# Expert units in another order, fixed and floating ones in turn

## The diff under test

The list of units gets another order; buffers, programs and the rows of each unit's output are untouched.

```
-UNITS = [("F", e) for e in range(32)] + [("f", j) for j in range(32)]
+UNITS = ([("F", e) for e in range(8)] + [x for j in range(24) for x in (("F", 8 + j), ("f", 31 - j))]
+         + [("f", j) for j in range(7, -1, -1)])
```

## The computation

```
def hier_moe(x, w_router_group, w_router_expert, w_gate, w_up, w_down):
    g_prob = softmax(xt @ w_router_group); g_top_p, g_top = top_k(g_prob, 1)       # 4 groups
    e_top_p, e_top = top_k(softmax(e_sel), 2)                                      # 2 of the group's 8 experts
    combine = sum(one_hot(expert_id, 32) * gates[..., None], axis=1)
    h = silu(einsum('nd,edf->nef', xt, w_gate)) * einsum('nd,edf->nef', xt, w_up)  # d 1024, f 256
    h = h * combine[..., None]
    y = einsum('nef,efd->nd', h, w_down)
x = layer_norm(alpha * x + mix); x = layer_norm(alpha * x + hier_moe(x))
```

## Where the time went without the edit

| what | value |
|---|---|
| median of 3 runs | 2076.36 us (2070.12 to 2077.73) |
| the profiled execution | 2067.37 us, span of its slowest core (core 6) 2065.9 us |
| spans of the 8 cores | 2047.5 to 2065.9 us |
| busy share of the span | PE 53%, DVE 40%, ACT 36%, POOL 29% |
| expert stage on core 6 | rows gathered from 1470 us on, last store landed at 1928 us |
| last stage on core 6 | 1928 to 2066 us |

### One profiled run, no edit

How to read it: one execution, slowest core, us unless ns; L and a number is a source line. 1 busy time by engine, 2 the same in 40 slices (tenths; PEclk the granted TensorE clock), 3 DMA queues, 4 the chain that set the end, 5 groups by cost and what they waited for, 6 DMA issues and landing times.

```text
span 2065.9 us, 31593 instructions; the slowest of 8 cores (2047.5 to 2065.9 us)
## 1 busy us (share of the span) xinstructions
PE 1098.0 (53%) x9969; PEld 712.2 (34%) x9969; DVE 824.6 (40%) x1862; ACT 741.7 (36%) x1562; POOL 594.9 (29%) x606
## 2 busy tenths in 40 slices
PE   0234145767566676656666645765266655658100
PEld 0213023545454554445454433543132222224000
DVE  1103444445555454445554334665312111112387
ACT  0121025454544545454544423432133222325333
POOL 3133442212222222212222222443411112224287
PEclk9855567777778777877777668986588888889655
DMA  7901259535454442436555314230599998873575
GB/s 104 130 2 41 82 95 111 71 43 72 62 72 63 59 67 41 62 45 70 62 63 62 4 31 116 77 77 24 189 318 319 327 321 275 271 255 114 163 230 180
DMA packets 98512, 246.40 MB, mean 119 GB/s; under 512 B 38077, under 2 KB 47336, under 8 KB 91536
## 3 DMA queue, kind: packets, MB, share of 16 engines
q0 software_dynamic: 52512, 124.73, 35.4%
q1 hardware_dynamic: 45840, 119.65, 19.1%
HBM read 283.66 MB, written 104.16 MB: 188 GB/s over the span
## 4 chain that ended last, share of the span: by engine, by line
PE 23%; DMA 23%; DVE 17%; issue 15%; ACT 13%; POOL 6%; DVEq 1%; POOLq 1%; ACTq 1%; SPq 0%; PEldq 0%
DMA y_buf<-ys 8%; DMA xg<-x1h,uflt 5%; DVE cb L1484 4%; PE pf L2500 3%; DMA rb<-y_buf,y_row 3%; DMA xbs<-x_s 2%; PE pb L1026 2%; DVE sm L1662 2%; ACT Pe L1464 2%; PE pf L2119 1%; DMA xg<-x1h,ufix 1%; PE pf L1142 1%; POOL tbl L2356 1%; DMA w_out_bf<-w_out 1%; PE pf L1095 1%
## 5 line engine op out<-in xcount | busy, mean ns | idle before, releaser
L1484 DVE SCALAR_TENSOR_TENSOR cb<-gT,cw,cb 128x256 f32<-128x256 f32 x288 | 165.7, 577 | 148.2 <-ACT cb L1297 127.3
L2603 DVE TENSOR_TENSOR hh<-pf,sg 128x256 bf16<-128x256 f32 x64 | 27.2, 425 | 249.7 <-ACT sg L2536 188.1
L1026 PE MATMUL pb<-xT,w_in_bf 128*128 128x256 bf16 x768 | 115.9, 302 | 15.5 <-ACT cb L1332 11.4
L1464 ACT ACTIVATE Pe<-pf,sm 128x256 bf16<-128x256 f32 x128 | 59.4, 469 | 174.1 <-DVE sm L1668 158.4
L1708 POOL TENSOR_TENSOR kbe<-knv,gt 128x512 bf16<-128x512 bf16 x16 | 16.6, 1039 | 352.2 <-ACT gT L1291 253.6
L2500 PE MATMUL pf<-wb,xTu 128*128 128x512 bf16 x304 | 97.5, 479 | 30.1 <-DMA wb<-w_pack 30.0
L2119 PE MATMUL pf<-w_out_bf,mixT 128*128 128x512 bf16 (+1 forms) x272 | 73.4, 432 | 65.8 <-ACT mv L2158 28.9
L2518 ACT COPY xTu<-pb 128x1024 bf16<-128x1024 bf16 x64 | 65.2, 1019 | 108.0 <-PE pb L2464 108.0
L2464 PE MATMUL pb<-idb,xg 128*128 128x128 bf16 x512 | 49.0, 247 | 75.2 <-DMA xg<-x1h,uflt 60.8
L2610 DVE COPY ys<-pf 128x512 f32<-128x512 f32 x64 | 43.9, 686 | 111.8 <-DMA y_buf<-ys 108.1
L1026 PEld LDWEIGHTS pb<-xT,w_in_bf 128*128 128x128 bf16 x768 | 75.8, 107 | 36.2 <-issue 20.1
(11 more groups left out here) (537 smaller groups left out, 3034.8 us busy)
## 6 DMA issues: line engine op xcount, KB each, us to landing
y_buf<-ys SPq DMA_DIRECT2D x64, 512.0 KB, 9.3
wb<-w_pack SPq DMA_DIRECT2D x18, 1536.0 KB, 24.3
mix_all<-w_pack SPq DMA_DIRECT2D x14, 1536.0 KB, 25.2
w_pack<-w_gate POOLq DMA_DIRECT2D x32, 512.0 KB, 21.3
w_pack<-w_up POOLq DMA_DIRECT2D x32, 512.0 KB, 23.2
w_pack<-w_down POOLq DMA_DIRECT2D x32, 512.0 KB, 25.6
xf<-x_p SPq DMA_DIRECT2D x16, 512.0 KB, 3.8
y_p<-ob SPq DMA_DIRECT2D x16, 512.0 KB, 3.2
```

What stands on the lines that cost most here:

```text
L1026: ins = t.matmul(W[c % 2][:, 0:ST], lhsT=k.w_in_bf[:, kc, 768 + c * 128:768 + (c + 1) * 128], rhs=xT[m % 2][:, kc, :], start=kc == 0, stop ...
L1464: a.activation(out=Pe[:, h, :], in_=bank[:, hh * 256:(hh + 1) * 256], func=AF.Exp, bias=sm[:, 1, h:h + 1], scale=0.125, accum_out=sm[:, 2, ...
L1484: v.scalar_tensor_tensor(out=cb[:, c, :], in0=gT[:, c, j:j + ST], scalar=k.cw[:, j, c:c + 1], in1=cb[:, c, :], op0=ALU.mult, op1=ALU.add). ...
```

## Measured

Change in run time: +2.6%.

The kernel got slower. The median is 2129.78 us (4 runs, 2125.78 to 2132.13) against 2073.93 us of the kernel before beside it (4 runs); the ratio is 1.0261, with a 95% interval of 1.0226 to 1.0296. The span of the profiled execution is 2128.0 us on core 6, against 2065.9 us. The last stage still takes 138 us on core 6 (1990 to 2128 us), so the loss lies in the expert stage. In some executions the cores of one die show a lower granted clock and take longer: ratios leave such slow runs out, and of the profile with empty pairs only, where cores 0 to 3 ran at 0.68, cores 4 to 7 are read.

The account below looks back on a forecast made before the run. Expert stage bound by full DMA (fixed units), row gathers (used floating) and engine work (empty): 32 x 7.3 + 18 x 8.0 + 14 x 4.1 = 435 us becomes 402, 33 less. Predicted 2043 us, 8 in 10 between 2018 and 2070.

Parts of the forecast that it names:

- What bounds the kernel before: Expert stage: 29 units take 212 us with DMA full, 20 wait on row gathers for 160, 15 empty ones take 62.
- the price of a pair of a fixed and a floating unit: Expert stage, new order: 9.3 us with an empty unit, 15.0 us with a used one against 15.3 before.
- the sum: Expert stage: 435 us before; after, 8 x 7.3 + 14 x 9.3 + 10 x 15.0 + 8 x 8.0 = 402 us.
- the 8.2 us of engine work in the prediction's pair: Pair of a fixed and an empty unit: 8.2 us of engine work beside 9.1 us of DMA, taken as 9.3.
- That the order as such would help: Expert stage: the new order of units, with no work removed or added, takes 33 us less; the last stage stays.
- The way to the slower side that the prediction named: Pairs: few loads in flight, row gathers compete with fixed loads; 100 us come back, about 2140 us; slower 0.09.
- The count of 18 used and 14 empty units on core 6: Expert stage: 14 floating units counted as empty, so 18 hold tokens, giving 14 empty pairs and 10 used pairs.

Follow-up runs that it names:

- the profile with empty pairs only: New order cut to 14 pairs of a fixed and an empty unit, the rest in old order, against the kernel before: median 2074.27 us, ratio 1.0032.

## Review

### Why the prediction was wrong

It said 2043 us, 33 us less, and gave slower a chance of 0.09; measured were 2129.78 us, 56 us more.

It said that fixed units in turn with floating ones, empty floating units first, would give the idle DMA engines the loads of the fixed units. What bounds the kernel before it read rightly in part: fixed units 7.3 us each at 318 GB/s, used floating ones (those that hold tokens) 8.0, empty ones 4.1 with the DMA engines a third busy. It also saw that the used floating units wait on a row gather that GpSimd issues behind a weight gather.

The step that failed is the price of a pair of a fixed and a floating unit. It took the larger of a pair's DMA time and its engine time and rounded up, 9.3 us with an empty unit and 15.0 us with a used one (with its own counts the sum is 402.6 us after, so 32 us less and not 33). That treats the pair as if loads and row gathers were free to start early. They weren't: on core 6 the pairs took about 12.2 and 21.0 us. With that core's 11 empty and 13 used pairs, 11 x (12.2 - 9.3) + 13 x (21.0 - 15.0) = 110 us were missed, against a stage that grew by 75 us where the sum, with these counts, says 27 less.

The main cause is the order in which GpSimd issues the gathers. Its program goes in order: it waits until the down-projection of a unit frees a weight buffer, issues the weight gather, and only then the row gather of the unit that needs its rows first. So each turn is: down-projection, weight gather, row gather landed behind 1.5 MB, transposes, projections, next down-projection. By the new order the unit with rows behind the weight gather is a fixed one, and SyncE starts another 1.5 MB for a fixed unit in the meantime. The rows landed 13.1 us after their issue in the median and not 9.0 as the floating rows had, and TensorE waited 177.2 us for them on core 6. In the old order only the used floating units ran in this turn; now the fixed ones of the pairs do too, which before ran on SyncE's queue with the DMA engines full. With each weight gather issued one step later, behind the next row gather, and nothing else changed, the new order took 1997.36 us instead of 2129.78, and a used pair on core 6 13.4 us instead of 20.4: that shows the cause. This edit does two things at once: the row gather no longer waits for the down-projection that frees a weight buffer, and it no longer stands behind the weight gather's 1.5 MB in GpSimd's queue. No run separates these two.

What the plain load adds was told apart. With the weights of the ten last paired fixed units left out, the fixed rows landed in 8.7 us and the kernel took 2094.73 us in one run. So the plain load beside the gather is worth 4.2 us per used pair, and the serial turn 16.8 us, with the DMA engines half idle. That turn alone is above the 15.0 us of the prediction. Part of it is TensorE's clock: behind a wait of 10 us it was 0.51 for 4 us, which made transposes and projections of one unit 1.9 us longer than those of the next at 1.00; the 8.2 us of engine work in the prediction's pair come from a stretch with a clock of 0.97. The Trainium skill's page "DMA: Bandwidth & Descriptors", section "Issuing engines are not separate DMA queues", says that transfers of all issuing engines run on the same 16 DMA engines and interleave; 13.1 against 8.7 us agrees with it.

That the order as such would help holds under a condition that the kernel didn't meet and the prediction didn't name. With the later weight gather in both, the old order takes 2021.22 us and the new one 1997.36, 24 us less where 33 had been forecast.

The way to the slower side that the prediction named, row gathers that compete with full fixed loads, did occur. It was priced at 6 us for 17 pairs, which gave about 2140 us, close to the measured time, but it was given a low chance. Its mechanism is half of what happened: the fixed load beside the gather is 4.2 us of a used pair, most of the 5.7 us by which such a pair is longer than its two units apart (21.0 against 15.3). It costs that only where the row gather is issued late: with the weight gathers one step later and every fixed load in place, TensorE waited 0.4 us for fixed rows in 210 us. Its only evidence was a row gather that landed in 17.7 us in the kernel before. That was the place that resembled the new order most: a fixed row gather issued 1.3 us behind a floating weight gather, at the border where the old order goes over from fixed to floating units (chain of before, core 6: start us, us, what):

```profile
1680.17 1.00 POOL wb L2658
1681.47 17.72 DMA xg<-x1h,ufix
```

The count of 18 used and 14 empty units on core 6 was off: it took units for empty as soon as they finished fast. The last used units had been loaded up to five units ahead and finished fast as well; by the traffic there are 21 used and 11 empty. That takes 6 us off the forecast gain, no more.

With only the first 14 pairs in turn and the other units in the old order, the ratio to the kernel before was 1.0032; two cores on which all 14 floating units of these pairs were empty had expert stages 16 and 19 us shorter. So the loss is one of the used pairs, and the cores under the whole change agree: the expert stage grew by 19 to 39 us on those with 9 used pairs and by 75 us on the one with 13.

### What to carry to other kernels

Before work is reordered to fill an idle DMA stretch, follow one full turn of waits through the program of the engine that issues the transfers. A turn that ends in a small transfer queued behind a large one can be longer than the bytes ask for: here it took 16.8 us with a third of a pair's bytes left out, and the DMA engines were half idle. An engine that issues in order should issue what is needed first and is free to go first, and the large transfer that waits for a buffer behind it; here that was worth 46 us in one order of units and 120 to 130 us in the other. And the row of a trace to price a new mixture by is the place where the old order has that mixture, even if it is a single row.

### What was not expected of the hardware

A plain load on SyncE's queue that starts 1 to 2 us after an indirect gather on GpSimd's still delays it: the landing of 256 KB of rows behind 1.5 MB of weights was 13.1 us with it and 8.7 us without. The next weight gather of 1.5 MB on GpSimd's own queue, issued 2.7 us behind a row gather in the kernel before, went with a landing of 9.0 us. Mixed plain and indirect transfers lost nothing in rate: with the weight gathers issued later, the new order moved 332 GB/s over 210 us with a DMA share of 1.00, against 318 GB/s in the old order's stretch of plain loads and few weight gathers.
